# A mixture-of-experts stage whose turns are blocks of up to 128 rows, listed on the chip

**Trace summary.** One profiled execution on the slowest core, in us unless ns is written; L12 is line 12 of the kernel. 1 busy time (PEld: TensorE's weight loads), 2 busy tenths in 40 slices (PEclk: granted clock), 3 DMA queues, 4 the chain that ended last, 5 costly groups with the idle time before them and its releaser, 6 DMA issues. The chain is left out here.

```text
span 2785.0 us, 46111 instructions
## 1 busy us (share of the span) xinstructions
PE 2660.6 (96%) x18752; PEld 1777.9 (64%) x18753; DVE 1000.7 (36%) x2298; ACT 666.3 (24%) x1408; POOL 502.6 (18%) x465
## 2 busy tenths in 40 slices
PE   6999999889999999999999999999998999999997
PEld 3555555455555555556777667766657778677784
DVE  2344454227676664113444444444341110000100
ACT  3344444122221120015222333233111110110110
POOL 0111111013332224222223222321100010000000
PEclk8999999899999999999999999999998999999999
DMA  7224222213333333101011100110239995684831
GB/s 242 67 76 124 66 66 77 91 45 91 105 107 119 109 107 83 52 17 48 4 30 32 32 21 13 32 32 2 70 109 370 332 309 179 201 265 156 267 95 30
DMA packets 315618, 297.60 MB, mean 107 GB/s; under 512 B 5824, under 2 KB 277312, under 8 KB 315328
## 3 DMA queue, kind: packets, MB, share of 16 engines
q1 hardware_dynamic: 309408, 273.17, 32.0%
q0 software_dynamic: 4896, 17.83, 2.4%
q10 hardware_dynamic: 1152, 4.19, 0.4%
HBM read 281.01 MB, written 12.58 MB: 105 GB/s over the span
## 5 line engine op out<-in xcount | busy, mean ns | idle before, releaser
L1723 PE MATMUL bank<-work,weight_ring 128*128 128x128 f32 (+1 forms) x2048 | 316.7, 316 | 1.0 <-ACT work L1773 1.0
L2189 PE MATMUL bank<-hidden,weight_ring 128*128 128x512 f32 (+1 forms) x768 | 308.7, 536 | 1.8 <-ACT work L2533 1.8
L1723 PEld LDWEIGHTS bank<-work,weight_ring 128*128 128x128 f32 x2048 | 290.1, 192 | 24.9 <-ACT work L1773 5.7
L639 PE MATMUL bank<-weight_ring,hidden 128*128 128x384 f32 x760 | 266.7, 495 | 4.9 <-ACT work L767 4.6
L1244 PE MATMUL bank<-hidden,weight_ring 128*128 128x384 f32 x704 | 238.6, 493 | 4.9 <-ACT hidden L424 4.9
L1390 DVE SCALAR_TENSOR_TENSOR weight_ring<-weight_ring,silu_c 128x256 f32<-128x256 f32 x308 | 213.6, 734 | 5.5
L639 PEld LDWEIGHTS bank<-weight_ring,hidden 128*128 128x128 f32 x760 | 138.0, 191 | 109.0 <-ACT work L767 16.6
L1244 PEld LDWEIGHTS bank<-hidden,weight_ring 128*128 128x128 f32 x704 | 133.2, 192 | 93.7 <-issue 7.0
L2189 PEld LDWEIGHTS bank<-hidden,weight_ring 128*128 128x128 f32 x768 | 134.9, 190 | 82.4 <-issue 68.1
L1244 PE MATMUL bank<-weight_ring 128*128 128x384 f32 x528 | 182.4, 496 | 0.3 <-DVE work L1398 0.3
L1895 DVE TENSOR_TENSOR work<-work,bank 128x128 f32<-128x128 f32 (+1 forms) x88 | 29.7, 337 | 422.5 <-ACT work L1779 422.5
(11 more groups left out here) (369 smaller groups left out, 3742.4 us busy)
## 6 DMA issues: line engine op xcount, KB each, us to landing
weight_ring<-in_moe_w_in SPq DMA_DIRECT2D x64, 1024.0 KB, 10.0
weight_ring<-in_ada_w SPq DMA_DIRECT2D x38, 1024.0 KB, 5.3
weight_ring<-in_ffn_w_in SPq DMA_DIRECT2D x44, 512.0 KB, 4.9
hidden<-in_moe_w_out SPq DMA_DIRECT2D x8, 2816.0 KB, 10.4
residual<-in_moe_w_out SPq DMA_DIRECT2D x8, 2816.0 KB, 16.0
work<-in_moe_w_in SPq DMA_DIRECT2D x16, 1024.0 KB, 8.8
weight_ring<-in_na_w_qkv SPq DMA_DIRECT2D x24, 512.0 KB, 7.8
weight_ring<-in_gdn_w_qkv SPq DMA_DIRECT2D x24, 512.0 KB, 5.4
```

Of the source, the lines that this page charges most:

```text
L639: mm = nc.tensor.matmul(m.psum[6][:, 0:3 * P], m.H[:, k, t * P:(t + 1) * P], weights(u)[:, k, :], start=(k == 0), stop=(k == KD - 1))
L1723: mm = nc.tensor.matmul(B[c % 4][:, ab * HALF:ab * HALF + N], w[:, ab, k, (c % 2) * P:(c % 2 + 1) * P], XG[:, k, 0:N], start=(k == 0), sto ...
L2189: mm = nc.tensor.matmul(B[b][:, c0:c0 + t1 - t0], W[:, s, k, :], m.H[:, k, t0:t1], start=(k == 0), stop=(k == KD - 1))
```

**Timings so far.**

| what | before |
|---|---|
| median of 3 runs | 2788.75 us (2785.65 to 2789.99) |
| the profiled execution | 2786.99 us, its span 2785.0 us |
| TensorE busy | 2660.6 us, 96% of the span |
| granted TensorE clock, mean | 0.978 |
| input products of the experts (L1723), on the chain | 15% of the span |
| output products of the experts (L1738), on the chain | 7% of the span |
| first input product starts, last output product ends | 2108.43 us, 2769.96 us |

**Task.**

```python
def _swiglu(h, w_in, w_out):
    a, b = jnp.split(h @ w_in, 2, axis=-1)
    return (jax.nn.silu(a) * b) @ w_out

def _moe(h, router, w_in, w_out):
    logits = (h @ router).astype(F32)
    top_v, top_i = lax.top_k(logits, MOE_TOP_K)
    top_w = jax.nn.softmax(top_v, axis=-1)
    gates = jnp.sum(jax.nn.one_hot(top_i, MOE_EXPERTS, dtype=F32) * top_w[..., None], axis=-2).astype(h.dtype)
    return sum(gates[..., e, None] * _swiglu(h, w_in[e], w_out[e]) for e in range(MOE_EXPERTS))
...
        xl = xl + ml[5] * ffn(hl)
```

**Change tried.** Both bodies are replaced by one with a single block of up to 128 rows. A list of turns is computed on VectorE and read by all engines: first the first block of each of the 8 experts, then all second blocks, and so on. There are at most 15 turns; entries past the last block are skipped. An expert with two blocks is thus visited twice, and its weights are loaded from HBM each time. Gather, scatter, the one-hot matrix (`SEL`) and `pick` shrink from 256 rows to 128.

```diff
-    TURNS = 2 * EXPERTS
+    BLOCKS = LAT // P
+    ITEMS = BLOCKS * EXPERTS
+    TURNS = EXPERTS + (2 * LAT - EXPERTS) // P
...
-    def rounds(eng, turn):
+    def turn_value(eng, c, it, low, high):
+        at = c * (TURNS + 1)
+        return eng.value_load(turns_i[0:1, at:at + TURNS + 1][:, bass.ds(it, 1)], min_val=low, max_val=high)
+
+    def rounds(eng, turn, first=0):
 
         eng.wait_ge(table_ok, 2)
-        most = eng.value_load(county[0:1, EXPERTS:EXPERTS + 1], min_val=0, max_val=LAT)
-        with eng.Fori(0, EXPERTS) as e:
-            mine = eng.value_load(county[0:1, bass.ds(e, 1)], min_val=0, max_val=LAT)
-            with eng.If(mine > P):
-                turn(e, 2)
-            with eng.Else():
-                turn(e, 1)
-        with eng.If(most > HALF):
-            with eng.Fori(EXPERTS, TURNS) as it:
-                turn(it, 2)
+        with eng.Fori(first, TURNS) as it:
+            there = turn_value(eng, 0, it, 0, 1)
+            with eng.If(there > 0):
+                turn(it)
...
-            def turn(it, e):
+            def turn(it):
+                e = turn_value(sp, 2, it, 0, EXPERTS - 1)
                 for j in range(SLABS):
                     sp.wait_ge(product, it * EK + min(2 * j + 2, EK))
...
-                    turn(e + EXPERTS, e)
+            rounds(sp, turn, first=1)
...
             def gather():
-                for b in range(2):
-                    nc.gpsimd.indirect_dma_start(out=XR[:, b, :], out_offset=None, in_=hidden,
-                                                 in_offset=bass.IndirectOffsetOnAxis(ap=row_next[:, b:b + 1], axis=0)).then_inc(gathered[b], 16)
-
-            def scatter(b):
-                nc.gpsimd.indirect_dma_start(out=m.out[0], out_offset=bass.IndirectOffsetOnAxis(ap=row_now[:, b:b + 1], axis=0),
-                                             in_=YS[:, b, :], in_offset=None, compute_op=ALU.add).then_inc(scattered[b], 16)
+                nc.gpsimd.indirect_dma_start(out=XR, out_offset=None, in_=hidden,
+                                             in_offset=bass.IndirectOffsetOnAxis(ap=row_next, axis=0)).then_inc(gathered, 16)
...
-                for b in range(2):
-                    scatter(b)
-                for b in range(2):
-                    pool.wait_ge(scattered[b], it * 16 + 16)
+                nc.gpsimd.indirect_dma_start(out=m.out[0], out_offset=bass.IndirectOffsetOnAxis(ap=row_now, axis=0), in_=YS, in_offset=None,
+                                             compute_op=ALU.add).then_inc(scattered, 16)
+                pool.wait_ge(scattered, it * 16 + 16)
+                pool.wait_ge(gathered, it * 16 + 32)
                 pool.sem_inc(ys_free, 1)
...
             def pick(n):
 
                 pe.wait_ge(built, n)
-                for b in range(2):
-                    for t in range(4):
-                        mm = nc.tensor.matmul(B[4][:, 2 * b:2 * b + 2], SEL[:, t, b * P:(b + 1) * P], now[:, 0:2, t], start=(t == 0), stop=(t == 3))
+                for t in range(4):
+                    mm = nc.tensor.matmul(B[4][:, 0:2], SEL[:, t, :], now[:, 0:2, t], start=(t == 0), stop=(t == 3))
                 mm.then_inc(picked, 1)
 
+            pe.wait_ge(rows_out, 6)
+            pick(1)
             pe.wait_ge(gain_out, 2)
-            pick(1)
-
-            def turn(it, nb):
-                N = nb * P
-
-                for b in range(nb):
-                    pe.wait_ge(gathered[b], it * 16 + 16)
+
+            def turn(it):
+                N = P
+                pe.wait_ge(gathered, it * 16 + 16)
                 for j in range(4):
                     for k in range(2):
-                        for b in range(nb):
-                            mm = nc.tensor.transpose(B[j][:, k * N + b * P:k * N + (b + 1) * P], XR[:, b, (2 * j + k) * P:(2 * j + k + 1) * P], ident)
+                        mm = nc.tensor.transpose(B[j][:, k * N:(k + 1) * N], XR[:, (2 * j + k) * P:(2 * j + k + 1) * P], ident)
                     mm.then_inc(x_turned, 1)
 
                 for c in range(EK):
@@ -1727,16 +1718,11 @@
                         pick(it + 2)
                 for half in range(2):
                     pe.wait_ge(out_in[half], it * 16 + 16)
-                    for b in range(nb):
-                        if (half, b) == (0, 0):
-                            pe.wait_ge(sum_out, it * 2 + 2)
-                        if (half, b) == (1, 1):
-                            pe.wait_ge(sum_out, it * 2 + 3)
-                        for k in range(EK):
-                            if (half, b) == (0, 0) and k >= 7:
-                                pe.wait_ge(gated, it * EK + k + 1)
-                            mm = nc.tensor.matmul(B[Y_BANKS[half][b]][:, :], GT[:, k, b * P:(b + 1) * P], out_pieces[half][:, k, :], start=(k == 0),
-                                                  stop=(k == EK - 1))
+                    pe.wait_ge(sum_out, it * 2 + half + 1)
+                    for k in range(EK):
+                        if half == 0 and k >= 7:
+                            pe.wait_ge(gated, it * EK + k + 1)
+                        mm = nc.tensor.matmul(B[Y_BANKS[half]][:, :], GT[:, k, :], out_pieces[half][:, k, :], start=(k == 0), stop=(k == EK - 1))
                     mm.then_inc(summed, 1)
 
             rounds(pe, turn)
...
             nc.vector.tensor_copy(now, table[:, :, 0, :]).then_inc(now_ok, 1)
             dve.wait_ge(now_ok, 1)
             one_hots()
-            nc.vector.tensor_scalar(of(2, 1), of(2, 0), float(-HALF), None, ALU.add).then_inc(rank_ok, 1)
-            nc.vector.tensor_copy(table[:, :, TURNS, :], table[:, :, 0, :]).then_inc(rank_ok, 1)
-            nc.vector.tensor_reduce(count[:, EXPERTS:EXPERTS + 1], count[:, 0:EXPERTS], AX.X, ALU.max).then_inc(table_ok, 1)
+
+            for r in range(BLOCKS):
+                nc.vector.tensor_scalar(held[:, r, :], count, float(P * r), None, ALU.is_gt).then_inc(listed, 1)
+            dve.wait_ge(listed, 4)
+            nc.vector.memset(held[:, 0, 0:1], 1.0).then_inc(listed, 1)
+            iota_e = const(m, C_IOTA, EXPERTS)
+            nc.vector.tensor_tensor(pairs_lower, iota_e.unsqueeze(1).broadcast_to([P, EXPERTS, EXPERTS]), iota_e.unsqueeze(2).broadcast_to([P, EXPERTS, EXPERTS]),
+                                    ALU.is_lt).then_inc(listed, 1)
+            dve.wait_ge(listed, 6)
+            nc.vector.tensor_tensor(before, held.unsqueeze(2).broadcast_to([P, BLOCKS, EXPERTS, EXPERTS]),
+                                    pairs_lower.unsqueeze(1).broadcast_to([P, BLOCKS, EXPERTS, EXPERTS]), ALU.mult).then_inc(listed, 1)
+            nc.vector.tensor_reduce(held_of, held, AX.X, ALU.add).then_inc(listed, 1)
+            dve.wait_ge(listed, 8)
+            nc.vector.tensor_reduce(rank, before, AX.X, ALU.add).then_inc(listed, 1)
+            nc.vector.tensor_tensor(earlier, held_of.unsqueeze(1).broadcast_to([P, BLOCKS, BLOCKS]), pairs_lower[:, 0:BLOCKS, 0:BLOCKS], ALU.mult)\
+                .then_inc(listed, 1)
+            dve.wait_ge(listed, 10)
+            nc.vector.tensor_reduce(earlier_of, earlier, AX.X, ALU.add).then_inc(listed, 1)
+            dve.wait_ge(listed, 11)
+
+            nc.vector.tensor_tensor(rank, rank, earlier_of.unsqueeze(2).broadcast_to([P, BLOCKS, EXPERTS]), ALU.add).then_inc(listed, 1)
+            dve.wait_ge(listed, 12)
+            nc.vector.tensor_scalar(rank, rank, 1.0, None, ALU.add).then_inc(listed, 1)
+            dve.wait_ge(listed, 13)
+            nc.vector.tensor_tensor(rank, rank, held, ALU.mult).then_inc(listed, 1)
+            dve.wait_ge(listed, 14)
+            all_turns = const(m, C_SLOT + 1, TURNS + 1)
+            nc.vector.tensor_tensor(chosen_item, rank.rearrange("p r e -> p (r e)").unsqueeze(1).broadcast_to([P, TURNS + 1, ITEMS]),
+                                    all_turns.unsqueeze(2).broadcast_to([P, TURNS + 1, ITEMS]), ALU.is_equal).then_inc(listed, 1)
+            dve.wait_ge(listed, 15)
+            nc.vector.tensor_reduce(turns_f[:, 0, :], chosen_item, AX.X, ALU.add).then_inc(listed, 1)
+            nc.vector.tensor_tensor(chosen_expert.rearrange("p n (r e) -> p n r e", r=BLOCKS), chosen_item.rearrange("p n (r e) -> p n r e", r=BLOCKS),
+                                    iota_e.unsqueeze(1).unsqueeze(1).broadcast_to([P, TURNS + 1, BLOCKS, EXPERTS]), ALU.mult).then_inc(listed, 1)
+            dve.wait_ge(listed, 17)
+            nc.vector.tensor_tensor(chosen_item, chosen_item, const(m, C_SLOT, ITEMS).unsqueeze(1).broadcast_to([P, TURNS + 1, ITEMS]), ALU.mult)\
+                .then_inc(listed, 1)
+            nc.vector.tensor_reduce(turns_f[:, 2, :], chosen_expert, AX.X, ALU.add).then_inc(listed, 1)
+            dve.wait_ge(listed, 19)
+            nc.vector.tensor_reduce(turns_f[:, 1, :], chosen_item, AX.X, ALU.add).then_inc(table_ok, 1)
             dve.wait_ge(table_ok, 1)
-            nc.vector.tensor_copy(county, count).then_inc(table_ok, 1)
```

(149 more changed lines are left out.)

**Effect.** Change in run time: +0.38%.

| what | before | after |
|---|---|---|
| median | 2787.6 us (7 runs, 2782.8 to 2789.99) | 2798.86 us (7 runs, 2797.17 to 2800.1) |
| ratio, with 95% interval | | 1.0038 (1.0028 to 1.0049) |
| span of the profiled execution | 2785.0 us | 2795.4 us |
| TensorE busy | 2660.6 us | 2670.5 us |
| first input product of the experts starts | 2108.43 us | 2107.37 us |

The kernel became 11 us slower. In the two profiled executions the difference is 10.4 us, and the table splits it: the turns take 11.45 us more, they start 1.06 us earlier, and the end takes as long as before.

What follows compares the result with a forecast made beforehand. The prediction took TensorE to bound the kernel where the change acts: 2788.75 us, plus 11 us for the turns and 3 us for the list, gave 2803 us, with 2795 to 2813 us as the range.

Steps and rivals of the forecast that it cites:

- 15 us for three splits: On TensorE: three two-block experts each become two one-block turns, 3 x (122.6 - 117.5) = 15 us longer.
- 4 us for the smaller `pick`: In the five other turns: `pick` on half the rows halves its 1.68 us, giving back 5 x 0.8 = 4 us.
- 6.7 us for a split: On TensorE: two one-block turns, 124.2 us, against one two-block turn, 117.5 us; narrower matmuls and a start paid twice.
- No wait for weights: In the turns: eleven weight loads instead of eight, at the 312 GB/s of a one-block turn, cause no wait.
- The DMA share: In a one-block turn before the change: already 0.99, which makes the upper end of the range, 2813 us.
- The list ahead of the first turn: On VectorE: about twenty list instructions, an estimated 7 us, delay the first gather by 2 to 3 us.
- the sum: Whole kernel: 2788.75 us before, plus 11 us on TensorE, plus 3 us for the list, is 2803 us.
- The end: After the last turn: one scatter less saves about 2 us, four skipped entries take about as much.
- The way to the other side: Rival: the 1 us gap at eleven turn starts closes and the list hides, 2789 us; within 0.2% had chance 0.07.

**Why the prediction was right.**

**The direction and the size.** The forecast was 2803 us, 0.5% slower, with 2795 to 2813 as the range; measured were 2798.86 us against 2787.6 us before. The main cause is that TensorE, which is busy all through the experts' turns, needs more time for eleven one-block turns (673.0 us) than it needed for five of one block and three of two (661.5 us). The forecast's 15 us for three splits, less 4 us for the smaller `pick`, are the 14.9 us and the 4.5 us in this account. The account of the profiled executions adds up:

| part of the turns' time | us |
|---|---|
| three two-block turns of 117.48 us become two of 61.22 us each: 3 x 4.96 | +14.9 |
| of this, 128 columns at a time and not 256: 3 x 2.6 | +7.7 |
| of this, three more starts, less 0.1 us in each `pick` | +7.2 |
| five other turns, `pick` on half the rows: 5 x 0.89 | -4.5 |
| the first turn's slow beginning, in these two executions | +1.1 |
| sum (measured: 11.45) | +11.5 |

**The two halves of a split.** The forecast gave 6.7 us for a split, less what `pick` gives back, and named both narrower matmuls and a start that is paid twice. Both are real, and about equal. With each 256-column product of the kernel before split into two of 128, those with the same weights one right after the other, the input products of a two-block turn took 78.84 us and not 76.29 us. (That kernel took 2802.33 us, but 4.5 us of it are two gaps behind two-block turns, which the changed kernel does not have.) With the transposes and the scaling taken out of all turns, the changed kernel's turns were only 4.6 us longer than those of the kernel before and no longer 11.5 us. The start of a turn is 1.12 us without an input product and about 1 us more in which the first ones wait for ScalarE: without it a turn took 59.08 us and not 61.22 us.

**No wait for weights.** The forecast let eleven loads pass in place of eight, because three one-block turns in a row had kept pace before. That held: TensorE was busy for 60.98 of 61.22 us beside 299 GB/s, and with nine tenths of the added loads left out the turn (61.22 us at 49 GB/s) and the time (2798.75 us) stayed the same. The DMA share of 0.95 in such a turn, which widened the range upwards, was not a sign of a limit: in the first turn the same queues moved 356 GB/s.

**The list ahead of the first turn was mis-sized, in its sign.** The forecast had the list of about 7 us delay the first gather by 2 to 3 us. The list took 6.9 us, but the gather came only 0.66 us later, and the first product 1.06 us earlier. Three things were overlooked. In the change, the matmuls that rank the rows stand ahead of those that spread the gains, so VectorE reads the counts at 2088.20 us and not at 2090.06 us. The one-hots of half the size take 0.87 us and not 1.14 us. And one gather is under way and not two: the chain waits 6.89 us for it and not 8.60 us; that the second gather makes the difference is argued, since no run takes it out alone. This is the 3 us by which the sum was too high, against the 11 us that the medians show (7.8 to 13.7 us by the interval of the ratio). Of the earlier start nothing is left when the first turn comes to its `pick` (2130.52 us in both kernels): in the first 6 us of products the granted clock was 0.68, where it was 0.86, so more of them ran at the lower of its levels, 1.2 GHz, before 2.4 GHz came back. TensorE had been idle for 12.1 us ahead of the first turn, where it was 10.0 us, but that this is the reason is not shown. The first 192 records took 23.15 us here and 22.09 us before; with a list of 11 turns they took 22.45 us behind 12.2 us of idle time, without the second loads 22.17 us behind 12.7 us, and in the kernel before with its products split 23.35 us behind 10.8 us. So the 1.1 us belong to these two executions, and whether the change causes them stays open.

**The end.** The forecast had one scatter less and four skipped entries cancel at about 2 us each, two sizes for which it named no row. They did cancel (15.04 us before, 15.05 us after), but each is larger: from the last product to the last landing it is 7.80 us and was 11.31 us, and the time behind the last copy rose from 3.4 us to 6.8 us. With a list of 11 turns and no skipped entry it fell to 2.2 us.

**The way to the other side** that the forecast named, the 1 us gap at each turn's start closing, did not come: the gap is 1.12 us in the changed kernel's turns as it was before. Nothing in the change moves the transposes ahead of the last output product. The other half of it, the list hiding behind the stored rows, came in part: before, the stored rows released the gather; after, VectorE's copies of row numbers and gates did, and only 0.66 us later.

**What to carry to other kernels.**

A block of work has a price that does not shrink with it: here 2.1 us for a turn's start and about 4 ns for each matmul record that has 128 columns and not 256. Where TensorE is the bound, cutting one block into two pays that price again, and it is read from the trace of before: the chain's length of the two kinds of turn, one against two of the other. More traffic beside it may be free, and whether it is can be read from turns that already run at the higher rate.

**What the runs showed of the hardware.**

A matmul record of 128, 256 and 512 columns in float32 (two records each matmul) came every 112.0, 216.5 and 429.3 ns (35.84 us / 320, 34.64 us / 160, 18.89 us / 44). Against the widest, a column costs 0.84 ns at 512, 0.85 ns at 256 and 0.88 ns at 128: the narrow one pays 4% more. The Trainium skill, "TensorE: Matmul & The Clock Gate", section on the back-to-back issue gap, says that in a stream of weight loads and matmuls both set the spacing, so that narrow matmuls come slower than their columns say. The direction agrees with the trace; no run here took a weight load away, so which of the two sets it at 128 columns is not shown.

At the start of a body that did not run just before, TensorE can stand without a wait that the profile shows. With twice as many input matmuls in the two-block body, 1.45 to 2.25 us of "issue" stood ahead of the turns behind a two-block turn. With the turns' starts left out, 8.59 us stood ahead of the first turn in the kernel before and 1.34 us in the changed one. In the changed kernel itself, with one body, no turn's start has such a gap, and in the kernel before none has. That the code has to be fetched is argued and not shown: the instruction queue moved 149 packets in the kernels with the split products, 132 before and 104 after, and only one packet moved in the 13 us around the gap of 8.59 us. The Trainium skill, "Runtime: NRT & Kernel Launch", section on instruction fetch mechanics, says that a taken branch out of the pages at hand waits for the target's page. In the kernel before, the first entry lies ahead of the wait for the gather, which would hide it.
